# Three of 195 expert-weight loads issued as two DMAs of 108 and 20 partitions in an encoder with a mixture of experts

### Which function is being tuned?

```python
def swiglu(t, w_gate, w_up, w_down):
    return (jax.nn.silu(t @ w_gate) * (t @ w_up)) @ w_down

def moe_swiglu(h, w_router, w_gate, w_up, w_down):      # 8 experts, top 2, D_FF_EXPERT = 3584
    ...
    for e in range(N_EXPERTS):
        out = out + combine[:, e:e + 1].astype(t.dtype) * swiglu(t, w_gate[e], w_up[e], w_down[e])
    return out.reshape(b, s, d)
```

### Which lines change?

Units 40, 90 and 140 are issued as two DMAs each, the first of partitions 0 to 107, the second of partitions 108 to 127. Both go out on the same queue, one behind the other, and count on the same semaphore, so that the count that stands for a landed unit is 16 higher for these units and for all later ones in their slots. The bytes, their places and the order of the units are as before.

```diff
 UNIT_LOADS = [1] * N_UNITS
 UNIT_LOADS[0] = 0
+SPLIT_ROWS = 108
+SPLIT_UNITS = (40, 90, 140)
+for _u in SPLIT_UNITS:
+    UNIT_LOADS[_u] = 2
...
-                sp.dma_start(dst, src).then_inc(ring_in[SLOT[u]], 16)
+                for part in (slice(0, SPLIT_ROWS), slice(SPLIT_ROWS, P)) if u in SPLIT_UNITS else (slice(0, P),):
+                    sp.dma_start(dst[part], src[part]).then_inc(ring_in[SLOT[u]], 16)
```

### What does the profiler show before the change?

The page is one execution under the profiler, slowest core; times in us unless marked ns, Lnnn a source line. Parts: engine busy times, 40 slices in busy tenths (PEclk is TensorE's granted clock), DMA queues, the critical chain, the costliest instruction groups (busy, mean ns, idle before and its releaser), DMA issues.

```text
span 1250.2 us, 25849 instructions
## 1 busy us (share of the span) xinstructions
PE 1226.3 (98%) x11515; PEld 852.8 (68%) x11515; DVE 598.6 (48%) x950; ACT 438.1 (35%) x662; POOL 12.7 (1%) x38
## 2 busy tenths in 40 slices
PE   7999999999998999999999999999999999999997
PEld 6878888888876777777778777734444565653454
DVE  6796555556697656664765737513111022310106
ACT  6675544446564454443754535400000000000002
POOL 3000000000000000000000000000000000000000
PEclk9999999999998999999999999999999999999999
DMA  9536844165105999999999999999999999999993
GB/s 337 154 143 256 313 159 168 64 245 158 45 1 219 421 421 424 419 422 412 420 424 418 424 423 420 423 427 425 427 427 424 427 425 425 421 424 428 423 428 149
DMA packets 92773, 419.14 MB, mean 335 GB/s; under 512 B 4792, under 2 KB 8928, under 8 KB 84464
## 3 DMA queue, kind: packets, MB, share of 16 engines
q1 hardware_dynamic: 91456, 416.30, 82.1%
q0 software_dynamic: 640, 1.12, 0.3%
q10 hardware_dynamic: 560, 0.01, 0.0%
HBM read 416.37 MB, written 1.05 MB: 334 GB/s over the span
## 4 chain that ended last, share of the span: by engine, by line
PE 93%; DMA 5%; DVE 1%; ACT 1%; issue 0%; SPq 0%; DVEq 0%; ACTq 0%
PE bank L2490 28%; PE bank L2078 15%; PE bank L2079 15%; PE bank L2080 15%; PE bank L2557 13%; DMA ring_after<-in_moe_w_down 3%; PE bank L2411 2%; DMA ring<-in_moe_w_down 1%; PE bank L2504 1%; PE bank L2144 1%; PE bank L2418 1%; PE bank L2156 1%; PE bank L2168 1%; DMA x<-in_x 0%; PE bank L2349 0%; PE bank L2419 0%
## 5 line engine op out<-in xcount | busy, mean ns | idle before, releaser
L1841 DVE TENSOR_TENSOR w_lo<-ring,w_hi 128x896 fp32r<-128x896 f32 (+2 forms) x192 | 201.9, 1088 | 80.1 <-ACT w_hi L928 75.1
L928 ACT ACTIVATE w_hi<-ring 128x896 fp32r<-128x896 f32 (+2 forms) x192 | 176.4, 949 | 111.8 <-PE bank L2080 84.9
L1205 ACT ACTIVATE silu_buf<-bank 128x448 f32<-128x448 f32 (+3 forms) x54 | 25.4, 486 | 403.5 <-PE bank L2490 403.5
L2078 PE MATMUL bank<-hi,act_hi 128*128 128x512 f32 (+1 forms) x400 | 154.4, 386 | 1.1 <-DVE lo L1351 1.1
L2080 PE MATMUL bank<-hi,act_lo 128*128 128x512 f32 (+1 forms) x400 | 152.5, 381 | 0.0
L2079 PE MATMUL bank<-lo,act_hi 128*128 128x512 f32 (+1 forms) x400 | 152.4, 381 | 0.0
L1351 DVE TENSOR_TENSOR lo<-raw_gu,hi 128x1024 fp32r<-128x1024 f32 x96 | 113.5, 1221 | 38.1 <-ACT hi L928 38.0
L1864 DVE TENSOR_TENSOR silu_buf<-silu_buf,bank 128x448 f32<-128x448 f32 (+3 forms) x54 | 28.7, 549 | 188.1 <-PE bank L2490 166.8
L2490 PE MATMUL bank<-ring,late_acts 128*32 128x448 f32 x1200 | 115.0, 539 | 0.0
L928 ACT ACTIVATE hi<-raw_gu 128x1024 fp32r<-128x1024 f32 x96 | 97.2, 1061 | 37.2 <-PE bank L2080 33.3
L2490 PE MATMUL bank<-ring,first_acts 128*32 128x224 f32 x2048 | 103.8, 354 | 0.6 <-ACT silu_buf L1205 0.6
(11 more groups left out here) (279 smaller groups left out, 1492.3 us busy)
## 6 DMA issues: line engine op xcount, KB each, us to landing
ring<-in_moe_w_down SPq DMA_DIRECT2D x58, 1792.0 KB, 20.3
ring<-in_moe_w_gate SPq DMA_DIRECT2D x57, 1792.0 KB, 19.9
ring<-in_moe_w_up SPq DMA_DIRECT2D x55, 1792.0 KB, 20.8
ring_after<-in_moe_w_up SPq DMA_DIRECT2D x9, 1792.0 KB, 22.8
raw_gu<-in_w_in SPq DMA_DIRECT2D x7, 2048.0 KB, 12.4
ring_after<-in_moe_w_down SPq DMA_DIRECT2D x6, 1792.0 KB, 21.3
ring_after<-in_moe_w_gate SPq DMA_DIRECT2D x6, 1792.0 KB, 21.1
raw_gu<-in_dense_w_gate SPq DMA_DIRECT2D x5, 2048.0 KB, 7.8
```

What stands on the lines that cost most here:

```text
L928: return nc.scalar.activation(out, in_, ACT.Copy, **kw)
L1205: nc.scalar.activation(out, gate, ACT.Silu).then_inc(e_silu_done, 1)
L1841: v.tensor_tensor(w_lo[:, n % WP, 0:b - a], flat(u)[:, a:b], w_hi[:, n % WP, 0:b - a], ALU.subtract).then_inc(w_lo_done, 1)
L2078: mm(out, ah, wh, start=start, stop=False, **kw)
```

### How fast was the old version?

| | before |
|---|---|
| median of 3 runs | 1253.61 us (1253.15 to 1254.1) |
| span of the profiled execution | 1250.2 us (its own time is not among the records) |
| TensorE matmuls busy | 1226.3 us, 98% |
| VectorE, ScalarE busy | 598.6 us, 438.1 us |
| chain that ended last | TensorE 93%, DMA 5%, VectorE 1%, ScalarE 1% |
| SyncE's DMA queue | 416.30 MB, 82.1% of 16 engines' span |
| unit loads, median from issue to landing | 19.9 to 22.8 us |

### What did the forecast say?

The prediction took TensorE and the DMA engines as both full, with the late eight engines setting the end. Its one added term was 4.8 us for additional rows; it forecast 1258.2 us, range 1252.3 to 1259.5 us.

### What happened to the run time?

The edit cost 2.9% of the run time.

| | before | after |
|---|---|---|
| median | 1253.86 us (4 runs, 1253.15 to 1254.91) | 1288.61 us (4 runs, 1286.57 to 1295.83) |
| ratio | 1 | 1.0289 (95% interval 1.0267 to 1.0312) |
| profiled execution: span, own time | 1250.2 us, not recorded | 1288.1 us, 1289.85 us |
| matmuls busy | 1226.3 us, 98% | 1235.9 us, 96% |
| DMA in the chain that ended last | 5% | 15% |

The account below looks back on a forecast made before the run.

Parts of the forecast that it names:

- Both TensorE and the DMA engines are full, and what the DMA engines lose comes out at the end: From 400 us on: TensorE busy 100 of 100 us, DMA share 1.01; faster loads could give back only 2.3 us.
- The parts go to twelve and ten engines: In each split unit: 108 rows go to twelve engines, nine each, and 20 rows to ten, two each.
- A row takes 0.54 us on whatever engine, so the change costs 3 rows x 3 units x 0.54 = 4.8 us: In split units: ten engines get 11 rows for 8, at least two of them among any eight late engines; 4.8 us added.
- Eight engines finish about 9 us after the other eight, and what they get in addition decides: At the end of the loads: share about 0.5 from 1222 to some 1232 us; the late eight's extra work lengthens the run.
- If the parts were spread over all 16 engines, the time would hardly change: In the split units: at most one row added per unit, 1.6 us, counted as no change; no separate chance given.
- If eight engines share a limit, relieving four of them helps: At the end: last load some 5 us earlier, TensorE's 2.3 us of waits gone, 1252 us; no separate chance given.

Follow-up runs that it names:

- the part of 108 partitions alone: Against the kernel after the change: units 40, 90 and 140 issue only the DMA of 108 partitions, the 20 other rows left out; 1281.23 us, ratio 1.0219.
- three in a row: Against the kernel after the change: units 90, 91 and 92 are split into 108 and 20 partitions instead of 40, 90 and 140; 1278.22 us, ratio 1.0195.

### Why was the prediction wrong?

The main cause of the measured outcome: as long as any DMA engine is in a load that covers fewer than all 128 partitions, in this stream of loads of all 128, nearly all packets take longer, about twice their time at the median. The likeliest reason, not shown, is that such a load deals the partitions out to the engines in another way than the whole loads do. With the split into 108 and 20 partitions the DMA rate fell to 196, 215 and 241 GB/s, from about 425, in three stretches of 17, 23 and 28 us with all engines busy; that is worth about 32.7 of the 37.9 us between the two profiled executions (34.8 us by the medians). Cutting the same three units into two DMAs along the columns, so that each still covers 128 partitions, cost nothing (1253.52 us); cutting them into 112 and 16 partitions, where all 16 engines take part in both, cost nearly as much as the change (1284.3 us); reading other rows from HBM into the usual partitions cost nothing (1253.05 us).

Point by point:

- *Both TensorE and the DMA engines are full, and what the DMA engines lose comes out at the end.* Right, and more than was meant: the loads were at 412 to 425 GB/s before and after each slow stretch, with the engines busy, and had no spare rate to catch up with, so all of the lost 32.7 us shows in the time: with 5.0 us more lost at the end of the loads it makes 37.7 of 37.9 us.
- *The parts go to twelve and ten engines.* Right: the 18 additional small packets of the profile are 3 x (12 + 10 - 16), and with the part of 108 partitions alone there were 12 fewer, 3 x (16 - 12), beside those of the rows left out.
- *A row takes 0.54 us on whatever engine, so the change costs 3 rows x 3 units x 0.54 = 4.8 us.* This is the step that failed. It took the time of a row from whole units, where each row of 14,336 bytes is moved at an undisturbed rate (nearly all packets of 3584 bytes take 140 ns), and used it for a stream in which the parts of 108 and 20 rows stand between whole loads. In the first slow stretch the median such packet took 275 ns, and in the third the packets of 14,336 bytes, which only whole loads have, took 1007 ns for 535. The price was therefore not for the additional rows of the fullest engine, but for all the traffic of 17 to 28 us. A slower rate of the packets was not among the prediction's terms at all. (The term itself gives 1253.61 + 4.8 = 1258.4 us; why the forecast stands at 1258.2 is not said.)
- *Eight engines finish about 9 us after the other eight, and what they get in addition decides.* After the change they were no longer eight: the share of busy engines in the last 10 us came down in steps from 0.32, five engines, where it had stood near 0.5, eight engines, before. The bytes not moved in the last 33 us of the loads were worth 11.1 us after and 6.1 us before. So the end did grow, by 5.0 us, about what the forecast allowed for; but with 112 and 16 partitions, where the shares are equal, it grew by 2.2 us too, so by this comparison some 3 us of it are left for the unequal shares.
- *If the parts were spread over all 16 engines, the time would hardly change.* Wrong, as the run with 112 and 16 partitions shows: equal shares, and 31.5 us more than before by the medians.
- *If eight engines share a limit, relieving four of them helps.* Nothing of that was seen: outside the slow stretches the rate was 412 to 425 GB/s as before, at the end five busy engines moved 136 GB/s where eight had moved 222, which is 27 GB/s for each in both, and the time did not come down.

Why the writing side disturbs is argued, not shown. The Trainium skill, "SBUF — State Buffer", section "Door 1: The DMA port swizzle", says that SBUF's 128 partitions lie behind 16 ports for DMA, and its page "DMA: Bandwidth & Descriptors", "The descriptor swizzle", that in a 128-partition transfer each engine writes a port of its own. By that, two engines meet at a port as soon as one of them is in a part with another dealing-out. All runs agree with it: the row cuts (108 and 20, 112 and 16, 108 alone, three in a row) slow, the column cut and the shifted source not. No trace here names engines or ports. That nearly all packets are slowed, also of engines that should have a port to themselves, is what the second page says in "Back-pressure in remote DMA" of a full SBUF port, which holds back the engines that share a path with it; it says so of copies between cores, where these are loads from HBM, and here too only the slowing of nearly all packets is shown. Left open is whether it is the partitions of each engine, or something else of a DMA with fewer than 128 partitions: no run gave the engines other partitions within a DMA of all 128, and none had a stretch of loads that were all cut by partitions in the same way, with no whole load beside them.

The length of a slow stretch is that of the passage of all engines. With the split into 108 and 20 partitions the first engine was done with the unit before the split one at 565.1, 789.7 and 1020.0 us, and the last engine with the split one at 583.6, 817.2 and 1050.2 us; the three slow stretches ran from 566 to 583, 793 to 816 and 1021 to 1049 us. The more the engines are out of step, the longer this takes, far beyond the unit's own 4.3 us. Three split units side by side cost 25.4 us in one stretch of 41 us, where three apart cost 34.8 us.

### What carries over to other kernels?

Where a stream of loads is the limit, do not cut a 128-partition load by partitions: cut it along the columns, where two DMAs cost the same as one here (1253.52 us with three loads cut, 1252.84 us without, ratio 1.0001). Judge a change of DMA shapes not by the rows of the fullest engine alone, but also by what it does to the loads under way beside it; in these runs the loads that kept all 128 partitions did no harm, and every load that did not slowed its neighbours. In a profile, a DMA share that stays near 1 while the rate falls to half says that packets of the same sizes have become slower, not that there is too little to move; the durations of single packets then show it.

### What was unexpected of the hardware?

- One load of 1.8 MB in parts of 112 and 16 partitions, or of 108 and 20, takes the whole core's DMA rate from about 425 to 195 to 241 GB/s for 14 to 29 us, although the shares of the 16 engines are equal in the one and unequal in the other. Loads of 128 partitions beside it are slowed as much: their packets of 14,336 bytes took 1007 ns for 535.
- The engines of one queue are not in step. In the kernel before, eight engines were done with the last unit at 1222.0 to 1224.7 us and the other eight at 1231.7 to 1233.3 us, though nearly all loads from 400 us on are of 128 partitions. This is not of the end alone: with unit 86 the two halves were done at 770.5 to 771.3 and 773.4 to 775.2 us, so the gap grows by some 6 us in 450. Why was not looked into.
